# Flags summed ahead of the third query unit, the skip branch ahead of key levels and silu table, and GpSimd splitting the first gate unit, in an eight-core decoder layer

### Which function is being tuned?

```python
h = rmsnorm(x, n1)
z = h @ w_in                                   # [u | q | f | i | gate]
y_pool, pool_new = pool_mix(z[..., :D_POOL], pool_prev, pool_start, w_pool, pool_scale)
y_rec, S_new = hgrn2_mix(z[..., D_POOL:], S0, lb, g_norm, lead)
x = x + jnp.concatenate([y_pool, y_rec], axis=-1) @ w_out
y_ffn, conv_new = conv_ffn(rmsnorm(x, n2), conv_prev, w_a, w_b, conv_w, conv_b, w_down)
return x + y_ffn, pool_new, S_new, conv_new

# in hgrn2_mix
q = jax.nn.silu(q) * REC_HEAD_F ** -0.5
log_f = jnp.logaddexp(jnp.log(lb), jnp.log1p(-lb) + jax.nn.log_sigmoid(f))
k = (1.0 - lb) * jax.nn.sigmoid(-f)
# in gla_chunk, G = cumsum(log_f): o = scores(q, k, decays) v + (q exp(G)) S
S_new = jnp.exp(G_last[:, :, 0, :])[..., None] * S + jnp.einsum('nhsd,nhsv->nhdv', k * jnp.exp(G_last - G), v)
```

### What does the change do?

Five edits, all in the order of work around the branch; no arithmetic changes.

- TensorE: the flags' matmul goes ahead of the third query unit; before, it was behind it.
- VectorE: between the flags and the branch stay `lo(10)` and `lo(11)`. `reach_keys` 0 to 2 and `take_query` 0 and 1 go behind the branch; `lo(12)` leaves VectorE.
- ScalarE: `hi(12)` and `hi(13)` go ahead of the exponentials of the decay tree; `keep_keys` 0 to 2 and `take_query` 0 and 1 go behind the branch. The silu table is loaded once, behind the branch, on both paths; the loads ahead of the branch and inside the block are gone.
- GpSimd: splits unit 12 as well, and does units 12 and 13 right behind its first history level.
- `low_on_dve`: unit 12 (U_G) counts as GpSimd's.

```diff
--- before.py
+++ after.py
@@ -329,7 +329,7 @@
         def low_on_dve(u):
             if u < U_G or U_UP <= u < U_UP + 2:
                 return True
-            return u % 2 == 0 and u != U_UP + 2
+            return u % 2 == 0 and u not in (U_G, U_UP + 2)
 
         def low_count(u):
             return sum(low_on_dve(i) == low_on_dve(u) for i in range(u + 1))
@@ -552,12 +552,12 @@
 
             for g in range(HEADS):
                 pe.wait_ge(f_taken, g + 1)
-                features(U_Q + g, B_Q[g], MAIN)
                 if g == 2:
 
                     pe.wait_ge(flag_ready, 1)
                     pe.wait_ge(v_taken, 1)
                     mm(ps[:, B_TOTAL, 0:HEADS], ones, flag[:, :], True, True).then_inc(total_done, 1)
+                features(U_Q + g, B_Q[g], MAIN)
 
             pe.wait_ge(skip_ready, 1)
             zero = pe.value_load(skip[0:1, 0:1], min_val=0, max_val=1)
@@ -970,25 +970,18 @@
             hi(10)
             hi(11)
             take_values(3)
+            hi(12)
             act.wait_ge(tree_ready, 2)
             A.activation(tree[:, TREE[1]:TREE[2]], tree[:, TREE[1]:TREE[2]], ACT.Exp).then_inc(decay_ready, 1)
+            hi(13)
             act.wait_ge(tree_ready, LEVELS + 1)
             A.activation(tree[:, TREE[2]:TREE_END], tree[:, TREE[2]:TREE_END], ACT.Exp).then_inc(decay_ready, 1)
             A.activation(few[:, :], few[:, :], ACT.Exp).then_inc(few_ready, 1)
-            keep_keys(0)
-            hi(12)
-            keep_keys(1)
-            keep_keys(2)
-            hi(13)
-            A.preload_act_table(ACT.Silu)
-            take_query(0)
-            take_query(1)
 
             act.wait_ge(skip_ready, 1)
             zero = act.value_load(skip[0:1, 0:1], min_val=0, max_val=1)
             with act.If(zero == 0):
                 rest_order = Order(act, hist["act_order"])
-                A.preload_act_table_set("natural_log_exp_and_others")
                 for u in range(RESIDENT):
                     w = (wf_raw, wv_raw)[u // 4][:, 2 * (u % 4):2 * (u % 4) + 2, :].rearrange("p k n -> p (k n)")
                     act.dma_start(w, weights[u]).then_inc(hist["weights"], 16)
@@ -1011,7 +1004,7 @@
                     history_exp(j)
 
                     act.wait_ge(hist["s_taken"], j + 1)
-                A.preload_act_table(ACT.Silu)
+            A.preload_act_table(ACT.Silu)
             act.wait_ge(hist_done, 1)
             act.dma_start(u_ext[:, :, 0:POOL_BUF], state_pool).then_inc(state_loaded, 16)
             act.dma_start(s_in[:, :, :], state_rec).then_inc(state_loaded, 16)
@@ -1054,6 +1047,11 @@
                 act.wait_ge(y_f, h + 1)
                 A.copy(mix_hi[:, 4 + h, :], o_t[h]).then_inc(mix_high, 1)
 
+            keep_keys(0)
+            take_query(0)
+            take_query(1)
+            keep_keys(1)
+            keep_keys(2)
             take_query(2)
             take_query(3)
             keep_keys(3)
@@ -1371,15 +1369,8 @@
                 v.tensor_tensor(u[:, 4:20], near[:, 0:N_OLD], r[:, 0:N_OLD], ALU.mult)
                 v.tensor_tensor(u[:, 20:WIN], near[:, 20:WIN], r[:, 20:WIN], ALU.mult).then_inc(u_taken, 1)
 
-            dve.wait_ge(v_done, 4)
             lo(10)
-            reach_keys(0)
             lo(11)
-            reach_keys(1)
-            reach_keys(2)
-            take_query(0)
-            take_query(1)
-            lo(12)
             dve.wait_ge(total_done, 1)
             own.mark(v.tensor_reduce(hsum[0:1, 0, 0:1], ps[0:1, B_TOTAL, 0:HEADS], mybir.AxisListType.X, ALU.max))
             own.settle()
@@ -1496,6 +1487,11 @@
                 dve.wait_ge(o_scaled, h + 1)
                 v.tensor_tensor(o_t[h], o_t[h], o_rstd[h], ALU.mult).then_inc(y_f, 1)
 
+            reach_keys(0)
+            take_query(0)
+            take_query(1)
+            reach_keys(1)
+            reach_keys(2)
             take_query(2)
             take_query(3)
             reach_keys(3)
@@ -1659,8 +1655,8 @@
                 pool.wait_ge(decay_ready, HEADS + min(l, 2))
                 left = blocks(keys[:, :, 0:HIST], l)[0]
                 own_step(G.tensor_tensor(left, left, siblings(hist_decays(l), l)[1], ALU.mult))
-                if l == 2:
-                    lo(13)
+                if l == 0:
+                    lo(12, 13)
             last_decays = hist_sums(LEVELS - 1)
             for stop, block_of in ((64, 1), (128, 2)):
                 left = keys[:, :, 0:stop]
```

### Where does the old version spend its time?

One profiled execution on the slowest core, in us unless ns is written; L12 is line 12 of the kernel. 1 busy time (PEld: TensorE's weight loads), 2 busy tenths in 40 slices (PEclk: granted clock), 3 DMA queues, 4 the chain that ended last, 5 costly groups with the idle time before them and its releaser, 6 DMA issues.

```text
span 369.6 us, 6484 instructions; the slowest of 8 cores (365.7 to 369.6 us)
## 1 busy us (share of the span) xinstructions
PE 341.9 (93%) x2566; PEld 328.9 (89%) x2566; DVE 250.1 (68%) x356; ACT 188.9 (51%) x297; POOL 227.7 (62%) x216
## 2 busy tenths in 40 slices
PE   2989999489999999999899999999999999999990
PEld 2877889388999889999899999999999999999980
DVE  2698899465288768588698898887877864231205
ACT  4771796344441245583655655655555566444310
POOL 0290004773097925578699999999799786454402
PEclk9998999879899999999999999999999999999995
DMA  7975902433131205655555455555565555655203
GB/s 186 304 254 126 312 25 89 141 91 115 59 114 59 64 2 152 189 172 172 175 165 175 172 175 177 190 193 176 173 174 172 178 180 186 196 172 172 63 0 116
DMA packets 18942, 55.52 MB, mean 150 GB/s; under 512 B 3926, under 2 KB 5334, under 8 KB 18908
## 3 DMA queue, kind: packets, MB, share of 16 engines
q1 hardware_dynamic: 17024, 54.63, 47.3%
q10 hardware_dynamic: 1884, 0.43, 0.6%
HBM read 53.34 MB, written 1.70 MB: 149 GB/s over the span
## 4 chain that ended last, share of the span: by engine, by line
PE 72%; DVE 4%; issue 2%; POOL 1%; ACT 1%; DVEq 0%
PE ps L471 71%; DVE tree L1161 1%; POOL w_both L360 1%; POOL act_f L1755 1%; DVE w_both L360 1%; DVE x L1631 0%; DVE tree L1159 0%; ACT conv L1125 0%; DVE late L1427 0%; DVEq L147 0%; DVE conv L1606 0%; DVE conv L1609 0%; DVE rstd L1163 0%; ACT conv L1129 0%; DVE late L1356 0%
## 5 line engine op out<-in xcount | busy, mean ns | idle before, releaser
L471 PE MATMUL ps<-h_hi,w_both 128*128 128x262 f32 (+1 forms) x896 | 168.6, 289 | 8.1 <-issue 6.7
L471 PEld LDWEIGHTS ps<-h_hi,w_both 128*128 128x128 f32 x896 | 141.4, 192 | 8.7 <-issue 8.5
L471 PE MATMUL ps<-h_lo,w_both 128*128 128x262 f32 (+1 forms) x448 | 128.8, 288 | 0.0
L360 POOL TENSOR_TENSOR w_both<-w_raw,w_both 128x1024 fp32r<-128x1024 f32 x41 | 101.4, 2474 | 32.9 <-ACT w_both L343 32.9
L343 ACT CAST w_both<-w_raw 128x1024 fp32r<-128x1024 f32 x86 | 88.7, 1039 | 17.7 <-DMA w_raw<-in_weights 17.7
L471 PEld LDWEIGHTS ps<-h_lo,w_both 128*128 128x128 f32 x448 | 86.6, 193 | 0.0
L360 DVE TENSOR_TENSOR w_both<-w_raw,w_both 128x1024 fp32r<-128x1024 f32 x45 | 64.7, 1438 | 31.6 <-ACT w_both L343 31.5
L471 PE MATMUL ps<-act_hi,w_both 128*128 128x262 f32 x352 | 64.4, 284 | 0.0
L471 PEld LDWEIGHTS ps<-act_hi,w_both 128*128 128x128 f32 x352 | 54.6, 189 | 0.0
L471 PE MATMUL ps<-act_lo,w_both 128*128 128x262 f32 x176 | 50.0, 284 | 0.0
L1606 DVE SCALAR_TENSOR_TENSOR conv<-ext,vec,conv 128x262 f32<-128x262 f32 x22 | 29.3, 1330 | 17.9 <-ACT conv L1125 17.9
(11 more groups left out here) (203 smaller groups left out, 516.0 us busy)
## 6 DMA issues: line engine op xcount, KB each, us to landing
w_raw<-in_weights SPq DMA_DIRECT2D x93, 512.0 KB, 3.7
x_raw<-in_x_win SPq DMA_DIRECT2D x3, 448.0 KB, 10.1
x<-in_x_win SPq DMA_DIRECT2D x1, 1048.0 KB, 12.8
out_y<-x SPq DMA_DIRECT2D x2, 393.0 KB, 3.4
w_raw<-in_weights SPq DMA_DIRECT2D x2, 256.0 KB, 5.5
x_raw<-in_x_win SPq DMA_DIRECT2D x2, 224.0 KB, 4.5
tab<-in_tables SPq DMA_DIRECT2D x1, 288.0 KB, 11.2
out_y<-x SPq DMA_DIRECT2D x1, 262.0 KB, 3.6
```

The costliest lines, as they stand in the source:

```text
L360: v.tensor_tensor(unit_lo(u), unit_raw(u), unit_hi(u).bitcast(F32), ALU.subtract).then_inc(done, 1)
L471: return nc.tensor.matmul(out, lhs, rhs, start=first, stop=last)
```

### How fast was the old version?

| what | value |
|---|---|
| median of the runs before | 372.31 us |
| profiled execution, its own time | 371.44 us |
| its span on the slowest core (core 7) | 369.6 us |
| spans of the eight cores | 365.7 to 369.6 us |
| TensorE busy, share of the span | 341.9 us, 93% |
| VectorE | 250.1 us, 68% |
| GpSimd | 227.7 us, 62% |
| ScalarE | 188.9 us, 51% |
| TensorE's longest pause on "issue" | 6.7 us |
| mean granted TensorE clock | 0.97 |

### Faster or slower?

The edit saved 1.0% of the run time.

The changed kernel takes 367.13 us (median) against 371.3 us for the kernel before in the same comparison: a ratio of 0.9899, 95% interval [0.9884, 0.9913]. That is 3.8 us less (0.0101 of 371.3), where 2.6 us was forecast. The profiled execution took 367.08 us, with a span of 365.2 us on its slowest core, now core 0 (before: 369.6 us on core 7).

The account below looks back on a forecast made before the run. TensorE, busy 93% of the span, was the bound, with a 6.7 us wait at the branch. The sequencer's lead gave -2.6 us on the slowest core, other terms 0: 371.44 - 2.6 = 368.8 us; 8-in-10 range 366.2 to 371.4.

Parts of the forecast that it names:

- The branch stays behind the query units, and its sequencer leads the array by 2.1 us: TensorE reads `skip` at 66.3, ahead of the array's end, and restarts at 72.5, not 75.22: -2.7 us on core 7.
- the rival that took a queue of 64: TensorE's sequencer further ahead: 32 loads with their matmuls, a lead of 3.8 us, time 367.1 us; longer lead, chance 0.12.
- The drained array: Rival at TensorE's branch: reading `skip` or jumping wants an empty array, so only 0.5 us gained, 370.9 us; chance 0.12.
- The flags' move costs 0, and `skip` is there early: Flags' matmul ahead of the third query unit costs 0; VectorE writes `skip` at 62.8 to 63.6, at least 5.4 us earlier.
- I keep 5158, what the slowest core shows: TensorE's jump over the history code was taken to stay at core 7's 5158 ns after the change.
- The alternative, -0.7 because engines disturb each other: If engines jumping together disturb each other, TensorE's jump falls to core 0's 4472 ns: another -0.7 us.
- Each engine loses some 5 to 6 us here: At the jump over the history code, each engine was said to lose some 5 to 6 us.
- The rival of the fetch that meets weights: TensorE's earlier jump stands behind one more weight unit, 3.7 us: restart at 76.2, +1.0, 372.4 us; chance 0.06.
- The clock, taken as 0: TensorE's clock behind the pause: a fall and today's loss in either program, so 0 us.
- the case that was priced at -1.5: TensorE's clock stays up in the shorter pause, so the 1.5 us lost at 0.50 is saved: -1.5 us.
- What stands behind the branch: Work moved behind VectorE's and ScalarE's branches: fourth silu ends near 75, TensorE asks at 79.8; cover near 5 us, cost 0.
- GpSimd ends by 76.2, cover 3.6 us: GpSimd's history levels, with one half more, end by 76.2; TensorE turns the keys after 79.8; cover 3.6 us, cost 0.

Follow-up runs that it names:

- experiment 6: Changed kernel with unit 12 split by VectorE ahead of the branch again, not by GpSimd: ratio 0.9948 to the kernel before.
- Experiments 9 and 10: SyncE holds weight loads from the fourth gate unit on until the first is done: 9 in the changed kernel, ratio 0.9878; 10 in the kernel before, 0.9988.
- experiment 5: Kernel before with the branches of VectorE and ScalarE taken out, their history block left out, so TensorE jumps alone: ratio 1.0001.
- Experiments 3, 4 and 7: Changed kernel: 3 without the three branches, 0.9873; 4 with one history turn instead of 14, 0.9878; 7 as 4, unit 12 back on VectorE, 0.9834.
- experiment 1: Kernel before with only the flags' matmul moved ahead of the third query unit: ratio 0.999.
- experiment 2: Changed kernel with the flags' matmul back between the third and fourth query unit: ratio 0.9938 to the kernel before.

### Why was the prediction right, and where it was off?

- *The branch stays behind the query units, and its sequencer leads the array by 2.1 us:* right, and the step that the sum rested on. The lead is 2.3 us on all eight cores, with 17 matmuls still to start; the prediction had some 18 pairs, the rival that took a queue of 64 had 32. The drained array falls as well: `skip` is read with the array busy. The time alone would have misled here, as 367.1 is what that rival gave.
- *The flags' move costs 0, and `skip` is there early:* right. The two low halves took 3.35 us, just over the upper of the two ends given (3.27). But the step did not say how narrow this is: with a third low half (experiment 6) five cores lose most of the lead.
- *"I keep 5158, what the slowest core shows":* **this term was off.** The jump's length isn't a property of the core. It took 3.84 to 4.26 us on seven cores and 5.62 on core 0, 0.48 less on the mean over eight. The alternative, -0.7 because engines disturb each other, had about the size; its cause is not shown. Experiments 9 and 10 show what stretches a jump in either kernel: weight loads under way. They do not show why the row is shorter after the change, since more data move beside the jump there (0.78 to 1.12 MB from 0.5 us ahead of it to its end, against 0.49 to 0.52). With loads under way the mean row is longer where VectorE jumps along with TensorE (4.78 us before, 5.14 on the five cores of experiment 6) than where it jumps ahead (4.29 and 4.55, and 3.94 on the other three); without loads it is not (3.67 against 3.63). The one run in which TensorE jumps alone changes the loads as well (experiment 5), so the cause stays open.
- *"Each engine loses some 5 to 6 us here":* true of TensorE and VectorE, not of ScalarE (experiment 5). No term of the sum hung on it.
- *The rival of the fetch that meets weights* had the right mechanism with the wrong sign and size. The meeting was there before the change too, and costs 0.7 to 1.1 us on the mean; it is not a whole unit's 3.7 us, and the longest row of any run, 6.02 us, stays below the 7.8 us from which it would have decided.
- *The clock, taken as 0:* on core 7 right (3.13 us at the lower level against 3.30). On cores 2, 4, 5 and 6 the clock stays at 1.00 behind the restart, the case that was priced at -1.5, and falls later instead, for 3.4 us that begin between 84.6 and 86.1. In the end 0 came out: from TensorE's restart to the end of the span the cores take 292.6 us on the mean, before and after.
- *The sum.* The mean pause fell by 3.2 us and not by 2.6: 2.7 from the lead and 0.5 from the shorter row. The mean of the eight spans fell by 4.9 us in the two profiled executions. As nothing is gained behind the restart, the other 1.7 lies ahead of the pause: the fourth query unit ends at 66.95 on the mean and not at 68.70. Much of that is chance: it ends at 67.66 in the second execution of the changed kernel, and near 30 us, long before anything that was changed, six cores of the kernel before ran at 0.50 for a while, against two after. For the slowest core, which the forecast was made for, chance came in as well: core 7 became 6.0 us shorter where 2.7 was forecast, and core 0, which sets the time now, only 0.5. That under 2% can't be told from no change was too careful: the interval is 0.003 wide.
- *What stands behind the branch:* right, with 4.3 us of cover on core 7 (77.60 less 73.29) where near 5 was forecast.
- *GpSimd ends by 76.2, cover 3.6 us:* the 75.90 and 3.5 us of core 7 look alike, but not for the reason given. GpSimd's row is 0.8 us longer than forecast (14.65 us from the end of the first level, against 13.9), and the 3.6 was reckoned to the first product of the key levels; to that it is 1.7 (77.60 less 75.90). Where the clock stays up, 0.8 to 1.1 us are left even to the turning. The prediction took this cover for a reserve. Experiments 3, 4 and 7 show that it is the ceiling for anything further gained at the branch.

### What carries over to other kernels?

A branch over far code costs a fetch, and a sequencer that leads its engine hides part of it, but only if the value branched on is ready before the sequencer arrives. So move the test's producer forward and let work that needs no answer stand between. The lead is a count of instructions (17 matmuls here), so longer instructions ahead of the branch hide more of it. Before pricing such a gain, compute the cover of each other engine after it, on every core: here GpSimd's cover, 0.8 to 1.1 us on half the cores, and GpSimd's own slower row ended the gain. And large transfers that are under way while a jump is taken stretch it, though here keeping them away was worth some 0.2% at most.

### What did the runs show that had not been expected?

- A far taken branch on TensorE took 3.34 to 4.06 us without weight loads beside it, 3.72 to 6.02 us in the kernels that load during the jump (core 1 of experiment 1, core 3 of experiment 2), and 0.36 us with 13 turns less to jump over.
- The lower clock isn't sorted by the pause's length alone: core 5 kept 2.4 GHz after 2.57 us of pause, while core 3 of experiment 9 restarted after 2.07 us at half that. Its window behind the restart, columns as in the earlier trace rows:

```profile
67.68:70.80 3.12, 3.12 (x14) 3.12 (x15) 2.66 (x4) 2.07 (x5) 2.92 (x3) 0.50 0.26 90
```

- Why core 0's jump is stretched most in both executions of the changed kernel (5.62 and 5.52 us), when it was among the shortest before (4.47 us), stays open.
